# Sixteen of eighteen expert passes through memory: the tail of a mixture-of-experts layer fed by one-hot products

## The chip, the cores and the metric

One Trainium2 chip, one of its cores. The time is the device time of one launch in microseconds. The kernel before took 1016.87 us, the median of three runs from 1016.44 to 1018.44.

## The reference, cut to what matters

One decoder layer for 520 tokens (512 of a prompt, 8 samples), model width 1024, all in float32. Attention, convolution and the first layer norm give x. Then:

```
ffn = hier_moe(x)      # router takes 2 of 32 experts for each token, gates g0, g1
                       # expert e: (silu(x @ w_gate[e]) * (x @ w_up[e])) @ w_down[e]
                       # ffn = g0 * y(expert 0) + g1 * y(expert 1)
x   = layer_norm(ALPHA * x + ffn, ln2_g, ln2_b)
ple = sigmoid(x @ w_ple_gate) * (p @ w_ple_proj)
x   = x + rms_norm(ple, ple_norm_g)
```

## The kernel before, in words

The program gives each engine its own instruction list; the engines meet at semaphores, and each of them runs its list in order. SP and GpSimd (POOL) issue most DMAs.

**Expert passes.** The 1040 routed rows (520 tokens, two experts each) are spread over blocks of CAP = 64 rows, one block for each expert, a second one for up to four experts, and further blocks only if the rows need them (the overflow loop; its body does not run in this trace). A pass works on a pair of blocks, 128 slots. There are NPASS = 18 passes over EPAIRS = 16 pairs of experts; pairs 3 and 4 are passed twice. For pass p GpSimd gathers 128 rows of x from x_scratch with an indirect DMA (L2222), TensorE turns them (rows_in, L1191), multiplies them with the pair's gate and up weights (gate_up, L1200) and, one pass later, the hidden rows with the down weights (down, L1220). ScalarE and VectorE copy one half each of the result from PSUM banks 6 and 7 to yb (rows_out, L1490 and L2084), and GpSimd scatters it to y_scratch by an indirect DMA (scatter, L2229): row k*T + t holds the result of token t's k-th expert. Slots without a token carry an index out of bounds.

**Weights.** Three slots in the arena hold the weights of three pairs. Pair k goes to slot k % 3, once the gate/up product of the last pass of pair k-3 is done (L670), its down weights once that pass's down product is done (L676). LAST_USE[k] is the last pass of pair k; the last pairs 13, 14 and 15 are used in passes 15, 16 and 17. Behind the last weights SP waits for pass 15 and loads the norm rows (L691) and w_plg (L693, 4 MB) into the slot of pair 13, then for pass 16 and loads x from x_scratch into fx (L697).

**Tail.** SP waits until all scatters have landed (L712) and loads both results of each tile to yl (L716). The tokens are five tiles, ROWS = 128, 128, 128, 128, 8, taken in the order ORDER2 = 0, 4, 1, 2, 3. ScalarE scales x by ALPHA (scaled, L1513). For each tile VectorE adds the two results times their gates (front, L2113, two instructions) and normalises (norm, L1887 to L1896); TensorE turns the tile (turn_x2, L1260); ScalarE copies it (turned, L1524); TensorE multiplies it with w_plg, 16 products over k and h (L1285, the last tile at L1293); ScalarE takes the sigmoid; VectorE multiplies with x1, which holds p @ w_ple_proj (gated, L2123), and with ple_norm_g (L2127), and adds (last, L2138). Tile 4 with its eight rows is done by narrow (L541): four products of 32 rows of w_plg's k side by side in the array, whose parts VectorE copies out (L2150) and narrow_sum (L547) adds up. front(0) waits for the norm rows and w_plg as well (s_plg, L2142).

## Time and profile before

| | us |
|---|---|
| median of three runs | 1016.87 |
| profiled execution, its time | 1018.54 |
| its span | 1016.8 |
| TensorE busy | 943.9 (93%) |
| VectorE busy | 415.8 (41%) |
| ScalarE busy | 244.0 (24%) |
| GpSimd busy | 94.6 (9%) |
| DMA, mean | 240 GB/s |

Positions are microseconds from the start of the span. PE is TensorE's matrix work, PEld its loading of the stationary side, DVE is VectorE, ACT ScalarE, POOL GpSimd, SP the sync engine. A float32 product shows as two matrix instructions. In a row for a stretch stand: from and to, its length, busy time and number of instructions of PE, PEld, DVE, ACT and POOL, TensorE's granted clock as a share of full speed, the share of time that the 16 DMA engines were busy, and GB/s. In a row for a group: line, engine, operation, output and input with shapes, count, then busy time in us, mean ns of one, and the idle time before them with what ended it. In a timeline: start, duration, engine, line, operation, count, and in brackets the idle time before with what ended it. In a row for a DMA queue: packets, MB, and the time of its packets as a share of 16 engines over the stretch. Engine names with a q stand for the engine's sequencer.

### The profile page before, as it was taken

To read this page: it belongs to the slowest core of one execution; us is meant where nothing else is said; L and a number is where in the kernel's file an instruction comes from. 1 tells how busy PE (TensorE), PEld (TensorE's weight loads), DVE (VectorE), ACT (ScalarE), POOL (GpSimd) and SP (SyncE) were. 2 spreads that over 40 slices of the span, in tenths; PEclk is the share of its full clock that TensorE was granted. 3 is DMA by queue.
4 is the path that set the end of the run, shared out by engine and by line. 5 is a ranking of instruction groups with operands and counts; after the bars stand their busy time and mean duration, and the time that the engine had idled before them with its cause. 6 is when DMAs were issued, how large, how long until landed. Compare 5 with 4: busy or idle time off the path is not lost.

```text
span 1016.8 us, 13801 instructions
## 1 busy us (share of the span) xinstructions
PE 943.9 (93%) x5204; PEld 563.9 (55%) x5204; DVE 415.8 (41%) x924; ACT 244.0 (24%) x517; POOL 94.6 (9%) x143
## 2 busy tenths in 40 slices
PE   7999998999999999999999999789999998980996
PEld 6777776777777755656678545543333332320442
DVE  0211379556533236686632342471112111113673
ACT  0122121032144014665720000121111110112344
POOL 0111211211212100000000000011111111110000
PEclk9999998999999988999999999799999998995899
DMA  9866796997987600011124971528999999997001
GB/s 377 298 238 238 276 332 221 307 328 281 317 296 246 238 27 19 28 36 40 63 89 145 415 310 41 228 73 343 424 420 424 422 424 424 424 409 293 1 22 63
DMA packets 62372, 244.11 MB, mean 240 GB/s; under 512 B 10865, under 2 KB 11634, under 8 KB 53090
## 3 DMA queue, kind: packets, MB, share of 16 engines
q1 hardware_dynamic: 43970, 189.07, 47.7%
q0 software_dynamic: 13152, 35.28, 9.6%
q10 hardware_dynamic: 5184, 18.88, 5.1%
q8 instruction: 42, 0.69, 0.3%
q14 instruction: 24, 0.20, 0.1%
HBM read 239.72 MB, written 14.87 MB: 250 GB/s over the span
## 4 chain that ended last, share of the span: by engine, by line
PE 72%; DMA 13%; DVE 9%; ACT 2%; issue 2%; SPq 1%; DVEq 0%; POOLq 0%; ACTq 0%
PE ps L775 16%; DMA arena<-in_wexp 9%; PE ps L1200 9%; PE ps L1131 5%; PE ps L1089 5%; PE ps L1285 4%; PE ps L1220 3%; PE ps L944 3%; PE ps L768 3%; PE ps L863 3%; PE ps L834 3%; DMA arena<-in_state 2%; PE ps L968 2%; DVE arena L1767 2%; PE ps L908 1%
## 5 line engine op out<-in xcount | busy, mean ns | idle before, releaser
L775 PE MATMUL ps<-arena 128*128 128x260 f32 x960 | 224.0, 389 | 6.3 <-DMA arena<-in_w 6.3
L775 PEld LDWEIGHTS ps<-arena 128*128 128x128 f32 x960 | 181.0, 192 | 41.7 <-issue 8.5
L1200 PE MATMUL ps<-arena 128*64 128x512 f32 x576 | 131.6, 610 | 9.8 <-DMA arena<-in_wexp 8.3
L1200 PEld LDWEIGHTS ps<-arena 128*64 128x64 f32 x576 | 42.9, 140 | 86.1 <-issue 84.1
L1619 DVE SCALAR_TENSOR_TENSOR arena<-arena,vec 128x512 f32<-128x512 f32 x120 | 81.7, 745 | 0.0
L2188 POOL DMA_DIRECT2D arena<-in_kv x96 | 51.8, 540 | 278.5 <-issue 272.4
L1220 PE MATMUL ps<-arena 128*64 128x512 f32 x288 | 67.4, 611 | 2.7 <-DMA arena<-in_wexp 2.0
L2074 DVE TENSOR_TENSOR arena<-ps,arena 128x256 f32<-128x256 f32 x18 | 7.6, 425 | 136.1 <-ACT arena L1484 136.1
L1131 PE MATMUL ps<-arena 128*128 128x512 f32 x128 | 56.1, 595 | 0.0
L1089 PE MATMUL ps<-arena 128*128 128x260 f32 x224 | 49.3, 382 | 0.0
L1089 PEld LDWEIGHTS ps<-arena 128*128 128x128 f32 x224 | 42.6, 190 | 6.5
L1285 PE MATMUL ps<-arena 128*128 128x512 f32 x96 | 44.0, 615 | 1.2 <-ACT arena L1524 1.2
L1220 PEld LDWEIGHTS ps<-arena 128*64 128x64 f32 x288 | 20.0, 139 | 38.0 <-issue 37.0
L1131 PEld LDWEIGHTS ps<-arena 128*128 128x128 f32 x128 | 23.9, 190 | 29.9 <-issue 29.9
L944 PE MATMUL ps<-arena 128*128 128x128 f32 (+3 forms) x128 | 40.3, 460 | 0.0
L1484 ACT ACTIVATE arena<-ps 128x256 f32<-128x256 f32 x18 | 6.9, 384 | 134.7 <-PE ps L1200 134.7
L1401 ACT ACTIVATE arena<-arena,nb 128x128 f32<-128x128 f32 (+1 forms) x64 | 36.0, 562 | 2.1
L1626 DVE TENSOR_REDUCE peak<-ps 128x1 f32<-128x512 f32 x16 | 11.0, 690 | 61.2 <-PE ps L838 61.2
L2084 DVE COPY arena<-ps 128x512 f32<-128x512 f32 x18 | 12.5, 692 | 56.5 <-PE ps L1220 56.5
L863 PE MATMUL ps<-arena 128*32 128x256 f32 x512 | 32.7, 398 | 3.1 <-DVE arena L1638 3.1
L2222 POOL DMA_INDIRECT arena<-x_scratch,idx x20 | 20.3, 1015 | 161.3 <-PE ps L1191 125.7
L1783 DVE CUSTOM_DVE_ANT_0 arena<-ps,con 128x128 f32<-128x128 f32 (+1 forms) x64 | 28.1, 487 | 12.7 <-PE ps L944 12.5
(309 smaller groups left out, 1124.0 us busy)
## 6 DMA issues: line engine op xcount, KB each, us to landing
arena<-in_wexp SPq DMA_DIRECT2D x32, 2048.0 KB, 23.4
arena<-in_kv SPq DMA_DIRECT2D x160, 272.0 KB, 8.5
arena<-in_wexp SPq DMA_DIRECT2D x32, 1024.0 KB, 25.9
arena<-in_kv POOLq DMA_DIRECT2D x96, 272.0 KB, 7.0
arena<-in_w ACTq DMA_DIRECT2D x36, 512.0 KB, 6.9
arena<-in_wo SPq DMA_DIRECT2D x8, 512.0 KB, 3.7
arena<-in_w_out SPq DMA_DIRECT2D x4, 1024.0 KB
arena<-in_w_plg SPq DMA_DIRECT2D x8, 512.0 KB
```

The costliest lines, as they stand in the source:

```text
L768: y = mm(ps[:, b + h, 0:TH], w[:, KC * (j % 2) + k], aT[:, k, h * TH:(h + 1) * TH], start=(k == 0), stop=(k == KC - 1))
L775: y = mm(ps[:, b + h, 0:TH], w[:, k], xT[:, k, h * TH:(h + 1) * TH], start=(k == 0), stop=(k == KD - 1))
L863: y = mm(ps[32 * bb:32 * bb + 32, 7, 0:KVL], pts[:, s, u * P + 32 * bb:u * P + 32 * bb + 32], kvr[:, s, bb, u, 2 * P + 32:REC], start=(u = ...
L944: y = mm(ps[:, bank, c0:c0 + (i + 1) * P], qT[:, p % 4, x, i * P:(i + 1) * P], kT[:, s, x, 0:(i + 1) * P], start=True, stop=True)
L1089: y = mm(ps[:, 2 * s + h, 0:TH], wo[s][:, k], oT[:, k, h * TH:(h + 1) * TH], start=(k == 0), stop=(k == KD - 1))
L1131: y = mm(ps[:, b + h, :], mixT[:, k, t * P:(t + 1) * P], wbig[:, k, h * 512:(h + 1) * 512], start=(k == 0), stop=(k == KD - 1))
L1200: y = mm(ps[64 * x:64 * x + 64, 2, :], xgT[:, k, 64 * x:64 * x + 64], wx[slot][:, x, k * 512:(k + 1) * 512], start=(k == 0), stop=(k == KD ...
L1220: y = mm(ps[64 * x:64 * x + 64, 6 + h, :], htT[:, c, 64 * x:64 * x + 64], wx[slot][:, x, o0:o0 + 512], start=(c == 0), stop=(c == 1))
L1285: y = mm(ps[:, b + h, :], fbT[:, u % 2, k], plg[:, k, h * 512:(h + 1) * 512], start=(k == 0), stop=(k == KD - 1))
L1401: av(q, q, ACT.Exp, bias=nb[:, x, i:i + 1], scale=SCALE, accum_out=rs[:, x, i:i + 1]).then_inc(s_ex, 1)
L1619: y = v.scalar_tensor_tensor(out=aT[:, c, 0:NPR], in0=win, scalar=wt, in1=aT[:, c, 0:NPR], op0=ALU.mult, op1=ALU.add)
L2188: pool.dma_start(rec[:, n % 2, SPN + j], a["kv"][bass.ds(pg, 1)].rearrange("a p n -> (a p) n")).then_inc(s_kvp[n % 2], 16)
```

## The change

The last two passes (DIRECT = 2) are no longer scattered. VectorE builds a 0/1 matrix for each of them, one row for a slot and one column for a token, and TensorE multiplies it with the pass's rows in yb, which gives the pass's contribution to each tile in PSUM (direct). The other 16 passes (NVIA) still go through y_scratch; since tokens of the last passes leave holes there, ScalarE's queue first fills y_scratch with zeros. The gates are written to a new tensor gate_scratch, and an indirect DMA for each pass brings the gate of each slot (slot_gates); rows_out multiplies by it while it copies. The gates are divided by ALPHA and epsilon by its square, so that x itself is no longer scaled. GpSimd adds both results from memory to x for four tiles, VectorE for the first one; VectorE then adds what PSUM holds. The product with ple_norm_g moves to GpSimd for four tiles. Tile 4 is no longer done by narrow: it takes 16 ordinary products. The places in the arena change: w_plg and the norm rows go to the slot of pair 14, x to that of pair 13. Each engine reads the overflow count before the passes and skips the loop as a whole when it is zero. Not shown: the same idea inside the overflow loop, which is not run, new semaphores and buffers.

```diff
+DIRECT = 2
+NVIA = NPASS - DIRECT
+ACOLS = (T + CAP - 1) // CAP * CAP
+A_HOT = A_PLT
+assert A_HOT + DIRECT * ACOLS <= A_EXT
+A_FX = A_W1
+A_YL = {0: A_FX + TILES * D, 1: A_FX + (TILES + 2) * D, 4: A_FX + (TILES + 4) * D}
+A_OY = A_FX + (TILES + 6) * D
+A_PLG = A_W2
+A_ROWS = A_W2 + 8192
+A_YL[2] = A_ROWS + 2 * D
+A_YL[3] = A_YL[0]
...
@@ sync @@
+            sp.dma_start(pgr[:], a["lnrows"][:, 4]).then_inc(s_plw, 16)
+            for k in range(2):
+                sp.dma_start(gd[k * T:k * T + NPR].rearrange("(t p) o -> p (t o)", p=P), gates[:, k, 0:TILES - 1],
+                             allow_slow_non_contiguous=True).then_inc(s_zf, 16)
+                sp.dma_start(gd[k * T + NPR:(k + 1) * T], gates[0:NS, k, TILES - 1:TILES]).then_inc(s_zf, 16)
...
+            def load_x(u):
+                t = ORDER2[u]
+                sp.dma_start(fx[0:ROWS[t], t], x1d[t * P:t * P + ROWS[t]]).then_inc(s_yl[u], 16)
+            def load_results(u):
+                t = ORDER2[u]
+                n = ROWS[t]
+                for k in range(2):
+                    sp.dma_start(yl[t][0:n, k], ybd[k * T + t * P:k * T + t * P + n]).then_inc(s_yl[u], 16)
             sp.wait_ge(m.y, LAST_USE[EPAIRS - 3] + 1)
+            for u in range(TILES):
+                sp.wait_ge(s_x1[u], 16)
+            for u in range(3):
+                load_x(u)
+            for x in range(2):
+                sp.wait_ge(s_yw[x], 16 * NVIA // 2)
+            for u in range(3):
+                load_results(u)
+            sp.wait_ge(m.y, LAST_USE[EPAIRS - 2] + 1)
             for k in range(2):
                 sp.dma_start(ln2r[:, k], a["lnrows"][:, 2 + k]).then_inc(s_plg, 16)
             for k in range(KD):
                 sp.dma_start(plg[:, k], a["w_plg"][:, k]).then_inc(s_plg, 16)
-            sp.wait_ge(m.y, LAST_USE[EPAIRS - 2] + 1)
-            for u, t in enumerate(ORDER):
-                sp.wait_ge(s_x1[u], 16)
-                sp.dma_start(fx[0:ROWS[t], t], x1d[t * P:t * P + ROWS[t]]).then_inc(s_fxl, 16)
-            sp.wait_ge(s_r, R_STEPS)
+            load_x(3)
+            load_results(3)
+            load_x(4)
+            sp.wait_ge(s_hot, 3 * DIRECT + 2)
+            load_results(4)
...
             overflow(sp, blocks, weights)
-            sp.wait_ge(s_ovd, 1)
-            for x in range(2):
-                sp.wait_ge(s_yw[x], 16 * NPASS // 2)
-            for u, t in enumerate(ORDER2):
-                n = ROWS[t]
-                for k in range(2):
-                    sp.dma_start(yl[0:n, t, k], ybd[k * T + t * P:k * T + t * P + n]).then_inc(s_yl[u], 16)
...
@@ tensor @@
+            def direct(u):
+                t, b = ORDER2[u], (0, 2, 6, 6, 6)[u]
+                n = ROWS[t]
+                if u == 0:
+                    pe.wait_ge(s_hot, 3 * DIRECT)
+                if u >= 3:
+                    pe.wait_ge(s_hf, HF_STEPS * (u - 1) + 2)
+                for i in range(DIRECT):
+                    if u == 0:
+                        pe.wait_ge(m.ya, NVIA + i + 1)
+                        pe.wait_ge(m.yd, NVIA + i + 1)
+                    for h in range(2):
+                        y = mm(ps[0:n, b + h, :], hot[:, i, t * P:t * P + n], yb[:, (NVIA + i) % 2, h * 512:(h + 1) * 512],
+                               start=(i == 0), stop=(i == DIRECT - 1))
+                        if i == DIRECT - 1:
+                            y.then_inc(s_dp, 1)
...
+            for u in range(3):
+                direct(u)
+            turn_x2(0)
             pe.wait_ge(s_plg, 16 * (KD + 2))
-            turn_x2(0)
             for u, t in enumerate(ORDER2):
-                b = 2 * (u % 2)
+                b, n = 2 * (u % 2), ROWS[t]
                 pe.wait_ge(s_hc, 2 * (u + 1))
-                if u >= 2 and u != 3:
+                if u >= 2:
                     pe.wait_ge(s_hg, u - 1)
-                if u == 1:
-                    narrow(6, lambda k: fbT[:, 1, k, 0:32], plg).then_inc(s_np, 1)
-                elif u < TILES - 1:
+                if u < TILES - 1:
                     for k in range(KD):
-                        if k == KD // 2 and u == 0:
-                            turn_x2(1)
-                        if k == KD // 2 and u == 2:
-                            pe.wait_ge(s_npc, 1)
-                            narrow_sum(2, nparts, 1).then_inc(s_h, 1)
-                            turn_x2(3)
-                        if k == KD // 2 and u == 3:
-                            turn_x2(4)
-                        if k == 0 and u == 3:
-                            pe.wait_ge(s_hg, 2)
+                        if k == KD // 2 and u >= 1:
+                            turn_x2(u + 1)
                         for h in range(2):
-                            y = mm(ps[:, b + h, :], fbT[:, u % 2, k], plg[:, k, h * 512:(h + 1) * 512],
+                            y = mm(ps[0:n, b + h, :], fbT[:, u % 2, k, 0:n], plg[:, k, h * 512:(h + 1) * 512],
                                    start=(k == 0), stop=(k == KD - 1))
                     y.then_inc(s_h, 1)
                     if u == 0:
-                        turn_x2(2)
+                        turn_x2(1)
+                    if u in (0, 2):
+                        direct(3 + u // 2)
...
@@ scalar @@
+            act.dma_start(ybd, a["zeros"]).then_inc(s_zf, 16)
...
+                act.wait_ge(s_gs[s], 16 * (p // 2 + 1))
+                b = PASS[p][0]
+                av(yb[:, s, 0:512], ps[:, 6, :], ACT.Copy, scale=gsl[:, b:b + 1]).then_inc(m.ya, 1)
+            act.wait_ge(s_r, R_STEPS)
+            blocks = act.value_load(ovi[0:1, 16:17], min_val=0, max_val=OVB)
...
-            def scaled(u):
-                t = ORDER2[u]
-                n = ROWS[t]
-                av(fx[0:n, t], fx[0:n, t], ACT.Copy, scale=ALPHA).then_inc(s_g0, 1)
...
@@ vector @@
+                dve.wait_ge(s_gs[s], 16 * (p // 2 + 1))
+                b = PASS[p][0]
+                v.tensor_scalar(yb[:, s, 512:1024], ps[:, 7, :], gsl[:, b:b + 1], None, ALU.mult).then_inc(m.yd, 1)
+            def one_hot(out, i, col, sem, done):
+                n = ACOLS // CAP
+                o3 = out.rearrange("p (j c) -> p j c", c=CAP)
+                v.tensor_copy(tok[:, i:i + 1], col).then_inc(sem, 1)
+                dve.wait_ge(sem, done + 1)
+                v.tensor_scalar(tok9[:, i], con[:, CEID:CEID + n], -float(CAP), tok[:, i:i + 1], ALU.mult, ALU.add).then_inc(sem, 1)
+                dve.wait_ge(sem, done + 2)
+                v.tensor_tensor(o3, con[:, CEID:CEID + CAP].unsqueeze(1).to_broadcast([P, n, CAP]),
+                                tok9[:, i].unsqueeze(2).to_broadcast([P, n, CAP]), ALU.is_equal).then_inc(sem, 1)
+            def summed_first(u):
+                t = ORDER2[u]
+                n = ROWS[t]
+                dve.wait_ge(s_yl[u], 48)
+                for k in range(2):
+                    v.tensor_tensor(fx[0:n, t], fx[0:n, t], yl[t][0:n, k], ALU.add).then_inc(s_hot, 1)
+                    dve.wait_ge(s_hot, 3 * DIRECT + k + 1)
...
+                if p == NVIA // 2:
+                    dve.wait_ge(s_pp, TILES)
+                    for i in range(DIRECT):
+                        b = PASS[NVIA + i][0]
+                        one_hot(hot[:, i], i, idx[:, b:b + 1], s_hot, 3 * i)
+            summed_first(0)
...
             def front(u):
                 t, b = ORDER2[u], HF_STEPS * u
                 n = ROWS[t]
                 x = fx[0:n, t]
-                dve.wait_ge(s_yl[u], 32)
-                dve.wait_ge(s_g0, u + 1)
-                y = yl[0:n, t]
-                for k in range(2):
-                    v.scalar_tensor_tensor(out=x, in0=y[:, k], scalar=gates[0:n, k, t:t + 1], in1=x,
-                                           op0=ALU.mult, op1=ALU.add).then_inc(s_hf, 1)
-                    dve.wait_ge(s_hf, b + k + 1)
+                pb = (0, 2, 6, 6, 6)[u]
+                if u == 0:
+                    dve.wait_ge(s_hot, 3 * DIRECT + 2)
+                else:
+                    dve.wait_ge(s_acp, 2 * u)
+                for h in range(2):
+                    dve.wait_ge(s_dp, 2 * u + h + 1)
+                    v.tensor_tensor(x[:, h * 512:(h + 1) * 512], x[:, h * 512:(h + 1) * 512], ps[0:n, pb + h, :],
+                                    ALU.add).then_inc(s_hf, 1)
+                dve.wait_ge(s_hf, b + 2)
                 norm(n, x, s_hf, b + 2, s_hr, u + 1, ln2r[:, 0], ln2r[:, 1])
 
             def gated(u):
...
-                dve.wait_ge(s_pm, u + 1)
-                if u >= 1:
-                    dve.wait_ge(s_fy, u)
-                v.tensor_tensor(pz[0:n], q, pgr[0:n], ALU.mult).then_inc(s_pzd, 1)
...
             front(2)
             gated(0)
-            dve.wait_ge(s_np, 1)
-            v.tensor_copy(nparts, ps[:, 6:8, :].rearrange("p h n -> p (h n)")).then_inc(s_npc, 1)
+            front(3)
             last(0)
-            front(3)
             gated(1)
+            front(4)
             last(1)
-            front(4)
             gated(2)
...
@@ gpsimd @@
+            pool.wait_ge(s_zf, 80)
+            def slot_gates(p):
+                b = block_of(p)
+                gp.indirect_dma_start(gsl[:, b:b + 1], None, gd, bass.IndirectOffsetOnAxis(ap=idy[:, b:b + 1], axis=0),
+                                     bounds_check=2 * T - 1, oob_is_err=False).then_inc(s_gs[p % 2], 16)
+            slot_gates(0)
             for p in range(NPASS):
+                if p + 1 < NPASS:
+                    slot_gates(p + 1)
                 if p + 4 < NPASS + 2:
                     gather(p + 4)
-                scatter(p)
-            pool.wait_ge(s_r, R_STEPS)
+                if p < NVIA:
+                    scatter(p)
...
+            def summed(u):
+                t = ORDER2[u]
+                n = ROWS[t]
+                pool.wait_ge(s_yl[u], 48)
+                for k in range(2):
+                    gp.tensor_tensor(fx[0:n, t], fx[0:n, t], yl[t][0:n, k], ALU.add).then_inc(s_acp, 1)
+                    pool.wait_ge(s_acp, 2 * u + k - 1)
+            def weighted(u):
+                n = ROWS[ORDER2[u]]
+                pool.wait_ge(s_pm, u + 1)
+                if u >= 1:
+                    pool.wait_ge(s_fy, u)
+                gp.tensor_tensor(pz[0:n], sg[0:n, u % 2], pgr[0:n], ALU.mult).then_inc(s_pzd, 1)
+            pool.wait_ge(s_plw, 48)
+            for u in range(1, TILES):
+                summed(u)
+            for u in range(TILES - 1):
+                weighted(u)
```

## Rows read from the trace of the kernel before

**Rows 1.** Engines by stretch: 360 to 390 and 700 to 760 us.

```profile
360.00:390.00 30.00, 27.93 (x204) 17.28 (x203) 13.67 (x40) 7.09 (x20) 0.00 (x0) 0.82 0.08 23
700.00:760.00 60.00, 60.00 (x294) 21.64 (x292) 10.73 (x21) 7.93 (x16) 10.14 (x10) 1.00 1.01 424
```

**Rows 2.** Groups by line and form, 686 to 898 us: TensorE's expert products.

```profile
L1200 PE MATMUL ps<-arena 128*64 128x512 f32 x532 | 121.0, 607 | 8.8 <-DMA arena<-in_wexp 8.3 <-ACT arena L1480 0.5
L1220 PE MATMUL ps<-arena 128*64 128x512 f32 x256 | 60.2, 613 | 2.0 <-DMA arena<-in_wexp 2.0
```

**Rows 3.** Chain of waits, 912 to 942 us: start, duration, what.

```profile
914.94 0.70 DVE arena L2084
...
916.49 6.91 DMA y_scratch<-arena,idy
...
923.86 7.96 DMA arena<-y_scratch
...
932.05 1.30 DVE arena L2113
...
939.09 1.95 PE ps L1260 x8
...
941.06 1.09 ACT arena L1524 x2
```

**Rows 4.** Chain of waits, 939 to 1010 us: TensorE's part.

```profile
942.20 8.85 PE ps L1285 x16
...
951.63 7.06 PE ps L1285 x16
...
959.57 3.61 PE ps L541 x32
...
973.77 13.73 PE ps L1285 x32
...
995.25 13.75 PE ps L1293 x32
```

**Rows 5.** Timeline of SP, its DMA issues from 894 us on.

```profile
894.51 0.83 SPq L691 DMA_DIRECT2D arena<-in_lnrows  x2
895.38 11.77 SPq L693 DMA_DIRECT2D arena<-in_w_plg  x8
910.15 2.72 SPq L697 DMA_DIRECT2D arena<-x_scratch  x5
923.47 4.40 SPq L716 DMA_DIRECT2D arena<-y_scratch  x10
```

**Rows 6.** Timeline, 664 to 692 us: routing's last step, first gate/up product.

```profile
679.74 0.17 DVE L2064 TENSOR_TENSOR gates<-gates,arena 128x5 f32<-128x5 f32 x1
...
682.42 7.09 PE L1200 MATMUL ps<-arena 128*64 128x512 f32 x32 [1.05 <-DVE arena L2070]
```

**Rows 7.** DMA, software queue: 880 to 898 us, then 686 to 690 us.

```profile
q0 software_dynamic: 437, 0.15, 3.3%
...
q0 software_dynamic: 17, 0.00, 1.0%
```

**Rows 8.** Timeline of VectorE, 914 to 916 us: last PSUM copy.

```profile
914.94 0.69 DVE L2084 COPY arena<-ps 128x512 f32<-128x512 f32 x1 [3.76 <-PE ps L1220]
```

**Rows 9.** Engines by stretch, around TensorE's idle time.

```profile
898.00:910.00 12.00, 12.00 (x48) 4.02 (x48) 0.42 (x1) 0.38 (x1) 0.00 (x0) 0.86 1.01 411
...
915.00:917.00 2.00, 0.00 (x0) 0.00 (x0) 0.63 (x1) 0.54 (x1) 0.51 (x1) 1.00 1.04 408
917.00:919.00 2.00, 0.00 (x0) 0.00 (x0) 0.00 (x0) 0.64 (x1) 0.47 (x1) 0.84 1.00 398
919.00:921.00 2.00, 0.00 (x0) 0.00 (x0) 0.00 (x0) 0.84 (x2) 0.00 (x0) 0.50 0.64 260
```

**Rows 10.** Timeline of TensorE, 568 to 600 us: narrow_sum with eight columns.

```profile
578.20 1.88 PE L547 MATMUL ps<-arena,con 128*8 128x512 f32 x4
```

**Rows 11.** Timeline of GpSimd, 342 to 346 us: four copies.

```profile
342.90 2.29 POOL L2203 COPY arena<-arena 64x512 f32<-64x512 f32 x4 [12.05 <-PE ps L863]
```

125 lines of the change are left out of this document (74 added, 51 removed).

## Prediction

> **What bounds the kernel now.** I read the stages first: busy time of each engine in stretches of the span [rows 1]. From 700 to 900 us the DMA engines stand at a share of 1.01 and some 424 GB/s: the expert weights bound that stage, while TensorE is busy too. The groups of TensorE there [rows 2] say how tight: of the whole stage it waited 8.3 us for gate and up weights and 2.0 us for down weights. The two resources are nearly level, but DMA never rests, so each microsecond of added DMA work arrives at the end of the stage.
>
> Then the chain of waits behind the last down product [rows 3]. The product ends near 914.9; the scatter of the last pass lands 6.91 us after its issue, the load of tile 0's results takes 7.96 us more, VectorE sums and normalises from 932.05, and TensorE resumes only at 939.09 with turn_x2(0): 24.2 us idle. From there to 1009.0 the chain is TensorE [rows 4]: five tiles of the product with w_plg, with few gaps. So there are two currencies: when turn_x2(0) starts, and how much TensorE work stands between it and the last product. SP's issues [rows 5] say what releases the tail's loads.
>
> **The change part by part.** All positions below are in the profiled execution (1018.54 us, span 1016.8), 1.7 us above the median; I carry the difference over to the median of 1016.87.
>
> *Start of the expert passes.* Four engines read the overflow count before the passes and wait for the routing's last step. It ends at 679.9, the first gate/up product starts at 682.42 [rows 6], so this is covered; without cover it costs up to 0.5 us. The two memsets and the table bias are hidden under idle engines. The zeroing of y_scratch (4.26 MB, issued by ScalarE when attention begins) meets DMA engines almost free, share 0.08 [rows 1]: 0, and 20 us (8.5 MB read and written at 424 GB/s) if they were full.
>
> *Gates through memory.* SP queues about 1040 four-byte writes behind the last expert weights it issues at 680; DMA is idle until the next weights at 689.7, so 0 to 2 us, taken as 0. GpSimd then issues 18 gathers of 128 four-byte elements, 2304 packets, nearly all inside the DMA-bound stage. No row shows a packet of exactly this kind. The software queue's packets, most of them under 512 B, took 3.3% of 16 engines over 18 us for 437 packets, 22 ns each, and in a quieter stretch 1.0% of 4 us for 17, 38 ns each [rows 7]. At 22 ns: 2304 x 22 / 16 = 3.2 us; at 38 ns 5.5 us; half as much as the first, 1.5 us, if absent slots are nearly free. I take +3.2, since that row comes from the saturated stage. The gathers are issued a pass ahead (12 us), so the waits in rows_out are covered; scaling inside the PSUM copies keeps their shape (0.69 us for 512 columns, [rows 8]). VectorE's one-hot masks (some 2.5 us) fall in its idle part of pass 9; their cover is over 5 us.
>
> The Trainium skill, "DMA: Bandwidth & Descriptors", Specifications, gives 512 B as the smallest transfer at line rate and says that smaller ones are read, modified and written. The rows agree in sign only: a tiny packet costs time out of proportion to its bytes. By that rule the gathers are no bargain, and its sentence changes no term here.
>
> *The head start.* The last two scatters and their reload leave the chain. What is late next is the load of w_plg and the norm rows. Before, they were issued at 894.5, into the slot of pair 13; now they go to the slot of pair 14 and wait for pass 16's down product, which is done at 910.15, where SP's next issue stands [rows 5]. front(0) still waits for all of them. Bytes queued from 897.8 on: down weights 2.1, x of three tiles 1.1, results of three tiles 2.1, norm rows and w_plg 5.2, in all 10.5 MB; at 410 GB/s, the rate of 898 to 910 [rows 9], 25.7 us, so 923.5. A bound from below is 910.15 + 12.4 = 922.6. From above: tile 0's 1 MB of results took 7.96 us where the rate alone wants 2.6, so up to 5.4 more: 928.9. I take 2.3 for the landing: 925.8. summed_first(0) and direct(0) are done by then (last copies out at 915.6, four one-hot products 3.4 us). front(0) loses two sums of 1.30 from memory's results and gains two from PSUM of 0.69; the rest took 939.09 - 932.05 - 2.64 = 4.4 us. So 5.8 us, and turn_x2(0) starts at 931.6 instead of 939.09: -7.5.
>
> *TensorE's work behind it.* A matrix instruction of 512 columns has a pitch of 0.43 us, two for each fp32 product: 32 take 13.73 [rows 4]. Added: (a) tile 4, eight rows, was done packed, 32 instructions in 3.61 us, and narrow_sum, 1.88; now it is an ordinary product of 16 over k and h. Are eight stationary columns cheaper? No: narrow_sum's own four instructions with 128x8 took 1.88, 0.45 each, like wide ones [rows 10]. So 13.73 - 3.61 - 1.88 = +8.2. (b) direct(3) and direct(4) stand between the products: 4 products each, 8 instructions, 3.43 us, together +6.9. direct(0) to (2), 10.3 us, lie in the idle gap, 915.7 to 926. (c) The stall in front of narrow_sum (about 0.7) goes; turn_x2(1) moves out of the first product with the same work; other handoffs hide under direct(3). Summed anew: transpose 1.95 and copy 1.15 as now, product 15.9 (8.85 + 7.06), turn and direct 4.0, then three times 14.8, direct 3.4, last 13.7: 84.5 us against 1009.0 - 939.1 = 69.9. So +14.6.
>
> VectorE and GpSimd must keep up. VectorE loses 2.6 and 1.2 us a tile. direct(4) ends near 987.5, front(4) 5.8 later at 993.4; turn_x2(4) is wanted at 994.4, half way through product 3. It fits by 1 us. If late, TensorE stands still by that much. GpSimd's sums: a copy of 512 elements took 0.57 us [rows 11], so a two-input sum of 1024 lies between 1.2 and 2.4 us; eight are 19 us at most, done before direct(3) at 952.
>
> Sum: -7.5 + 14.6 + 3.2 = +10.3, so 1028.8 for the profiled execution and **1027.2** for the median.
>
> **The rivals.** (B) *VectorE and GpSimd block each other.* As sums run on GpSimd beside front(0), each of VectorE's two instructions with two SBUF inputs may wait for one GpSimd sum of up to 2.4 us: +4.9, 1032.1. No overlap of such instructions is in the trace. The Trainium skill, "SBUF — State Buffer", SBUF: two separate sides, has this as a rule: the shared port pair is locked for the whole instruction. It speaks against moving sums there; no row here shows it.
>
> (C) *No head start: the change does not do what it says.* The tail's weights land so late that turn_x2(0) starts at 939 as now: the change then has only moved the wait. 14.6 + 3.2 = +17.8, 1034.7. For it: landing 7.96 us for 1 MB; against it: 13 us are there for 5.2 MB at 410 GB/s.
>
> (D) *TensorE stays at its upper clock.* The granted clock was 1.00 up to 917, 0.84 over 917 to 919 and 0.50 (1.2 GHz) after it, some 3.5 us idle [rows 9]. The restart cost 8.85 - 7.06 + 0.9 = 2.7 us. If direct(0) to (2) end later or the weights land at 923.5, the gap shrinks under that: -2.3 - 2.7, 1022.2.
>
> (E) *Not slower.* Eight stationary columns do cost a quarter after all, so that tile 4's product takes 3.6 us: it decides at that one product, -10.1, 1017.1. Rows 10 speak against it. With (D) on top it would be 1012.1, the only faster outcome I can build.
>
> **How the numbers follow.** Forecast 0.50, with its own range 1023 to 1032 (packets 1.5 to 5.5 us, landing 923.5 to 928.9); (B) 0.12; (C) 0.10; (D) 0.17; (E) 0.06; (E) with (D) or something unseen 0.05. A measurement of this kernel can tell about 0.2%, 2 us, from no change. Faster 0.05, same 0.06, slower 0.89. The range 1020.0 to 1034.5 leaves out (E), the faster case and half of (C).
>
> **What would show it.** Head start: first turn_x2 at about 931.6 plus 3.2, released by VectorE, and front(0) released by w_plg's load. Tail work: about 84.5 us from it to the last product, with 32 instructions for tile 4 in 13.7 us and two blocks of one-hot products of 3.4 us between tiles. Packets: the last gate/up product, at 897.96 before, starts near 901, with a longer wait for weights. (B): GpSimd sums over 2.5 us beside VectorE instructions longer than 1.3. (D): the granted clock at 1.00 in the first product. The prediction is wrong if the start of turn_x2(0) is before 928, if tile 4's product is short, or if the expert stage does not lengthen.

## The result, and the profile after

The changed kernel takes 1034.51 us (median of four runs, 1032.24 to 1037.04), the kernel before 1017.60 beside it (1016.44 to 1018.44): ratio 1.0168, 95% interval 1.0134 to 1.0202. It is slower by 16.9 us, where 10.3 had been forecast, and lies just above the range's upper end of 1034.5. The profiled execution of the changed kernel took 1032.37, its span is 1030.7.

Three stretches of the two profiles carry the difference. In each kernel I take the start of the first gate/up product, the start of the last one, the first transpose of the tail (turn_x2(0)) and the end of the last product:

| us | before | after | after, once more |
|---|---|---|---|
| first gate/up product | 682.4 | 677.2 | 683.4 |
| expert stage, to the last gate/up product | 215.5 | 221.1 | 220.6 |
| from there to turn_x2(0) | 41.1 | 40.1 | 39.8 |
| tail, to the end of the last product | 69.9 | 84.5 | 85.8 |
| end | 1009.0 | 1022.8 | 1029.6 |

The first line is not the change's: granted clocks differ from execution to execution at the start of attention. The stretches 370 to 380 and 390 to 400 of the changed kernel (columns as in [rows 1]), first in its first profile, then in its second:

```profile
370.00:380.00 10.00, 9.77 (x40) 5.54 (x39) 9.24 (x27) 3.21 (x13) 0.00 (x0) 1.00 0.99 341
390.00:400.00 10.00, 10.00 (x57) 6.49 (x57) 7.12 (x28) 8.90 (x30) 0.00 (x0) 1.00 0.14 46
```

```profile
370.00:380.00 10.00, 10.00 (x35) 5.79 (x35) 6.64 (x20) 0.45 (x3) 0.00 (x0) 0.71 0.92 319
390.00:400.00 10.00, 10.00 (x48) 6.55 (x48) 5.04 (x20) 5.06 (x16) 0.00 (x0) 0.85 0.12 46
```

Same code, clock 1.00 in one and 0.71 and 0.85 in the other, and 6 us between their first gate/up products. The kernel before had 0.72 and 0.86 there, and 0.84 and 0.98 in another profile (the one of its variant below), so neither level belongs to the change. So I compare stretches, not positions, and the remaining three lines say where the 17 us are: some 5 in the expert stage, 15 in the tail, less a head start of 1 instead of 7.5.

The tail, timeline of TensorE (the answer to [rows 4]):

```profile
938.34 1.97 PE L1329 MATMUL ps<-con,arena 128*128 128x128 f32 x8 [4.20 <-DVE arena L1957]
941.57 15.49 PE L1346 MATMUL ps<-arena 128*128 128x512 f32 x32 [1.27 <-ACT arena L1586]
...
957.59 3.70 PE L1317 MATMUL ps<-arena 128*128 128x512 f32 x8
961.22 7.03 PE L1346 MATMUL ps<-arena 128*8 128x512 f32 x16
968.18 1.09 PE L1329 MATMUL ps<-con,arena 128*128 128x128 f32 x8
969.20 14.10 PE L1346 MATMUL ps<-arena 128*8 128x512 f32 x32
...
990.88 3.60 PE L1317 MATMUL ps<-arena 128*128 128x512 f32 x8
```

L1317 is direct, L1329 turn_x2, L1346 the product with w_plg. Once it has begun, TensorE has no gap worth the name, and its blocks are those of the sum: direct(3) and direct(4) at 3.7 and 3.6, tile 4's product with eight stationary columns (128*8, the 16 at 961.22 and half of the 32 behind them) as long as any other. A group can run across two tiles, so its 14.10 is two halves.

Ahead of the tail, the chain of waits (the answer to [rows 3]; L738 and L740 issue the norm rows and w_plg):

```profile
908.80 0.35 SPq L738
...
914.90 15.91 DMA arena<-in_w_plg
930.81 0.02 issue
930.84 1.30 DVE arena L2219 x2
...
935.11 3.18 DVE arena L1957
938.29 0.04 issue
938.34 1.98 PE ps L1329 x8
```

The scatter and the reload of results are gone from it. In their place stands the load of w_plg: it lands at 930.81, 22.0 us behind pass 16's down product (908.77) and 32.6 behind the start of the last gate/up product (898.25), and VectorE's first norm, which waits for it, comes after. VectorE and GpSimd in that stretch (timelines of each; L2167 is summed_first, L2149 its half of rows_out, L2376 GpSimd's sums):

```profile
915.02 6.65 DVE L2167 TENSOR_TENSOR arena<-arena 128x1024 f32<-128x1024 f32 x2 [5.13 <-DMA arena<-y_scratch]
921.71 0.75 DVE L2149 TENSOR_SCALAR arena<-ps,gsl 128x512 f32<-128x512 f32 x1
930.84 1.28 DVE L2219 TENSOR_TENSOR arena<-arena,ps 128x512 f32<-128x512 f32 x2 [8.37 <-DMA arena<-in_w_plg]
```

```profile
912.57 4.75 POOL L2376 TENSOR_TENSOR arena<-arena 8x1024 f32<-8x1024 f32 x2 [13.89 <-DMA arena<-y_scratch]
918.17 5.71 POOL L2376 TENSOR_TENSOR arena<-arena 128x1024 f32<-128x1024 f32 x2 [0.86 <-DMA arena<-y_scratch]
```

VectorE's two sums take 3.3 us each beside GpSimd's, and the last rows leave PSUM only behind them.

The expert stage, TensorE's groups from 686 to 898 (the answer to [rows 2]):

```profile
L1240 PE MATMUL ps<-arena 128*64 128x512 f32 x512 | 116.5, 608 | 12.4 <-DMA arena<-in_wexp 11.9 <-ACT arena L1544 0.5
```

The wait ahead of the last gate/up product ends at 898.25 and falls out of this window; with it TensorE waits 15.2 us for gate and up weights in the whole stage, and not at all for down weights, instead of 8.3 and 2.0 [rows 2]: 4.9 more, nearly all of the stage's 5.

### The profile page after: what moved, and what is told of

The parts are those of the page before. It is cut to its first block, busy times and chain, and to the rows that moved or that the text cites. A ratio compares the mean times of both kernels' runs of the same rounds, so it can differ in the third digit from the quotient of the medians.

```text
span 1030.7 us, 13814 instructions
## 1 busy us (share of the span) xinstructions
PE 963.5 (93%) x5240; PEld 568.4 (55%) x5240; DVE 418.6 (41%) x928; ACT 240.6 (23%) x512; POOL 142.5 (14%) x172
## 4 chain that ended last, share of the span: by engine, by line
PE 71%; DMA 14%; DVE 9%; ACT 2%; issue 2%; SPq 1%; DVEq 0%; ACTq 0%
PE ps L815 16%; DMA arena<-in_wexp 10%; PE ps L1240 9%; PE ps L1346 6%; PE ps L1171 5%; PE ps L1129 5%; PE ps L808 3%; PE ps L1260 3%; PE ps L984 3%; PE ps L903 3%; PE ps L874 3%; DMA arena<-in_state 2%; PE ps L1008 2%; DVE arena L1828 2%; DMA arena<-in_w_plg 2%
## 5 line engine op out<-in xcount | busy, mean ns | idle before, releaser
L1240 PE MATMUL ps<-arena 128*64 128x512 f32 x576 | 132.3, 613 | 17.6 <-DMA arena<-in_wexp 15.2
L1346 PE MATMUL ps<-arena 128*128 128x512 f32 (+1 forms) x128 | 57.7, 607 | 1.3 <-ACT arena L1586 1.3
L1171 PE MATMUL ps<-arena 128*128 128x512 f32 x128 | 56.1, 595 | 0.0
L1346 PEld LDWEIGHTS ps<-arena 128*128 128x128 f32 (+1 forms) x128 | 21.3, 170 | 34.8 <-issue 34.8
```

The costliest lines, as they stand in the source:

```text
L1171: y = mm(ps[:, b + h, :], mixT[:, k, t * P:(t + 1) * P], wbig[:, k, h * 512:(h + 1) * 512], start=(k == 0), stop=(k == KD - 1))
L1240: y = mm(ps[64 * x:64 * x + 64, 2, :], xgT[:, k, 64 * x:64 * x + 64], wx[slot][:, x, k * 512:(k + 1) * 512], start=(k == 0), stop=(k == KD ...
L1346: y = mm(ps[0:n, b + h, :], fbT[:, u % 2, k, 0:n], plg[:, k, h * 512:(h + 1) * 512], start=(k == 0), stop=(k == KD - 1))
```

## The experiments

The kernel before took 1017.7 to 1017.9 in the median beside every run, so I give times and the ratio. "Head" is the time from the end of pass 16's down product to turn_x2(0): 29.0 in the kernel before (27.2 in its variant below), 29.6 and 27.6 in the two profiles of the changed one. It has to be read with care, because the last gate/up product stands ahead of that end and took from 7.1 to 10.0 us, by the clock that it was granted. The start of that product, where the last expert weights have landed, is the steadier landmark. From there, in us:

| | w_plg landed | turn_x2(0) |
|---|---|---|
| kernel before, its variant | | 41.1, 40.5 |
| changed kernel, two profiles | 32.6, 32.3 | 40.1, 39.8 |
| rest of the loads later | 32.4 | 38.0 |
| VectorE makes the sums | 32.3 | 37.9 |
| own semaphore | 32.7 | 35.6 |
| together, two profiles | 32.8, 32.5 | 28.1, 27.8 |
| together, w_plg first | 30.9 | 28.8 |

**The changed kernel once more.** No edit.

> The changed kernel itself, once more, as the base for the others. In its first profile the stretch from 360 to 395 us ran at a granted clock of 1.00 where the kernel before had fallen to 0.72, and reached the output projection 4.5 us earlier. Theory 'clock by chance': this stretch is fast in some executions and slow in others, and the times lie in two groups, near 1032 and near 1037. Rival 'brought by the change' (ScalarE's queue filling y_scratch with zeros there): every profile shows the fast stretch.

1034.92 us, ratio 1.0167 (1.0129 to 1.0204): the result stands. Stage 220.6, head 27.6, tail 85.8. VectorE at the start of front(0):

```profile
936.32 1.28 DVE L2219 TENSOR_TENSOR arena<-arena,ps 128x512 f32<-128x512 f32 x2 [10.89 <-PE ps L1317]
```

The row names direct as what ended the wait, but front(0) needs only direct(0), and direct's 20 instructions from 925.57 to 936.31 go on with direct(1) and direct(2). Of the 20, direct(0) has only the first four; the last load of w_plg was issued at 920.5 and took 15.8 us to land, which is 936.3. So w_plg decides here too, 20.1 us behind pass 16's product.

**The rest of the tail's loads later.**

```diff
             for k in range(KD):
                 sp.dma_start(plg[:, k], a["w_plg"][:, k]).then_inc(s_plg, 16)
+            sp.wait_ge(s_plg, 16 * (KD + 2))
             load_x(3)
             load_results(3)
             load_x(4)
```

> Only edit: SP issues the loads of x and results of the last two tiles when w_plg has landed, instead of right behind it. Theory 'shared queue': w_plg (5.2 MB with the norm rows) lands late, 22.0 us behind its first issue, because 3.1 MB queued behind it are served beside it; it should land in 17 to 18 us, VectorE's front of the first tile start 4 to 5 us earlier, and the time fall by 4 to 5 us. Rival 'own bytes': landing is set by the transfer itself and by the DMA engines that lag; no change in the landing, time within 1 us.

1035.48 us, ratio 1.0175 (1.0138 to 1.0212): no gain. The landing did not move either. It comes 18.9 us behind pass 16's product, but 32.4 behind the start of the last gate/up product, as in the changed kernel (32.6 and 32.3); the first figure is smaller only because that product took 10.0 us here instead of 7.1 and 8.8. In a profile whose queue is untouched (the one without one-hot products of the last two tiles, below) it is 18.8 as well. So the recorded rival "own bytes" holds, and not the theory. What the profile does show is a norm of 5.6 us instead of 7.5, since no sum of GpSimd ran beside it. Where the time goes until w_plg lands at 934.63 is in the stretches:

```profile
904.00:908.00 4.00, 4.00 (x12) 1.33 (x10) 0.00 (x0) 0.00 (x0) 0.00 (x0) 0.50 0.90 351
908.00:912.00 4.00, 4.00 (x20) 1.40 (x18) 0.00 (x0) 0.00 (x0) 0.00 (x0) 0.97 0.63 220
912.00:916.00 4.00, 4.00 (x20) 1.29 (x16) 0.67 (x2) 0.62 (x2) 0.00 (x0) 1.00 1.00 344
...
928.00:934.63 6.63, 5.35 (x13) 1.62 (x10) 0.00 (x0) 0.00 (x0) 0.00 (x0) 1.00 0.58 230
```

From 902.25 to 934.63 the DMA engines moved 10.8 MB, which at 410 GB/s is 26.4 us. The three stretches up to 916 fall short of that rate by 3.1 us' worth of bytes, the last one by 2.9: 32.4 in all. In the last stretch the DMA share is 0.58: part of the 16 engines are done while others still have packets. In the changed kernel the engines move later loads in that time (12.0 MB up to the landing), and w_plg lands no later for it. Of the eight loads of w_plg the first seven land some 1.3 us apart, the eighth 2.9 us behind the seventh here and 3.1 there.

**VectorE makes the sums.** GpSimd's `summed` goes; VectorE does them in front(u).

```diff
-                    dve.wait_ge(s_acp, 2 * u)
+                    dve.wait_ge(s_yl[u], 48)
+                    for k in range(2):
+                        v.tensor_tensor(x, x, yl[t][0:n, k], ALU.add).then_inc(s_acp, 1)
+                        dve.wait_ge(s_acp, 2 * u + k - 1)
...
-            for u in range(1, TILES):
-                summed(u)
```

> Only edit: VectorE instead of GpSimd adds the results of tiles 1 to 4 of the order, just in front of adding what PSUM holds. Theory 'GpSimd and VectorE block each other': the two sums of the first tile on VectorE (3.31 us each) and the last instruction of the first norm (3.18 us) fall to about 1.23 and 1.28 us; the first transpose of the tail comes 1.9 us earlier, time -1.9 us. Rival 'own length': they stay long, and as VectorE has 2.5 us more for each tile the time stays or rises by up to 2 us.

1034.73 us, ratio 1.0174 (1.0137 to 1.0212). The same two instructions, and the one after which the rows leave PSUM, in VectorE's timeline:

```profile
913.56 2.49 DVE L2167 TENSOR_TENSOR arena<-arena 128x1024 f32<-128x1024 f32 x2 [4.58 <-DMA arena<-y_scratch]
916.09 0.75 DVE L2149 TENSOR_SCALAR arena<-ps,gsl 128x512 f32<-128x512 f32 x1
929.66 1.28 DVE L2222 TENSOR_TENSOR arena<-arena,ps 128x512 f32<-128x512 f32 x2 [12.83 <-DMA arena<-in_w_plg]
```

2.49 for two instead of 6.65, the rows out at 916.8 instead of 922.5, and VectorE then stands 12.8 us until w_plg lands, at 929.66. The mutual blocking is real, but while w_plg decides only the last instruction of the norm (1.29 instead of 3.18) lies on the chain: turn_x2(0) comes 1.9 to 2.1 us earlier in this profile, which the medians of four runs do not show.

**Who comes first in the queue.** w_plg goes back to the slot of pair 13, x and the results of the tail to that of pair 14, and SP issues them in that order; summed_first moves behind the last rows_out.

```diff
-A_FX = A_W1
+A_FX = A_W2
...
-A_PLG = A_W2
+A_PLG = A_W1
```

> Edit: the places of w_plg with the norm rows and of x with the results are exchanged, so that w_plg is loaded behind pass 15 as in the kernel before, and x and the results behind pass 16; the first tile's sums come behind VectorE's last PSUM copy. Theory 'the load behind pass 16 is the bound': now 1.6 MB of the first tile are the last thing that its front waits for, which land near 920; front of the first tile starts near 923 instead of 930.8, time -7 to -8 us. Rival 'same bytes': the same 10.5 MB have to land before the front can start, whatever their order; start near 929 to 931, time within 2 us.

1038.15 us, ratio 1.0207 (1.0170 to 1.0245): no gain, and 3 us more in the median than the changed kernel beside it, with intervals that overlap. In VectorE's timeline, now another load is the last one:

```profile
930.01 2.49 DVE L2166 TENSOR_TENSOR arena<-arena 128x1024 f32<-128x1024 f32 x2 [12.89 <-DMA arena<-y_scratch]
```

w_plg was issued from 900 on, the results of the first tile from 911.9, and they land at 930.0, 29.0 us behind the start of the last gate/up product instead of w_plg's 32.6. These 3.6 us are lost again: the two sums (2.49, and 0.95 until front(0) starts) now lie behind the landing, so that front(0) starts at 933.45, 32.5 behind the landmark, and two instructions of its norm take 3.4 and 3.2 us beside GpSimd's sums. An earlier slot for one load moves the wait to the load behind it.

**Tile 4 packed again.** narrow, narrow_sum and nparts come back for tile 4, direct(3) stands behind narrow_sum in the middle of the third tile's product, and turn_x2 and last(0) go back to their old places.

```diff
...
+                if u == 1:
+                    pe.wait_ge(s_hf, HF_STEPS * 2 + 2)
+                    narrow(6, lambda k: fbT[:, 1, k, 0:32], plg).then_inc(s_np, 1)
...
```

> One part of the change is undone: tile 4's product is packed again (the eight contraction blocks of its columns side by side, then one summing product), where the change made it an ordinary product of 32 instructions. The two one-hot products of tiles 3 and 4 stay in the tail. In the profile of the changed kernel the ordinary product of tile 4 takes 13.7 us and the tail from the first transpose to the last product 84.5 us. The prediction put the packed form at 8.2 us less. If that step is right, the tail takes about 77 us and the time is about 8 us below the changed kernel's 1034.5, near 1026.5. Rival: something else ends the tail (the norms and gates of VectorE, the products' own order), then the tail still takes 82 to 85 us and the time stays at 1031 to 1035.

1027.83 us, ratio 1.0115 (1.0086 to 1.0144): 6.7 us less, and the tail is 76.4 us. TensorE's timeline has 3.64 for the 32 packed instructions and 1.88 for the four that sum them. The step of 8.2 us holds (84.5 to 85.8, less 76.4, is 8.1 to 9.4).

**No way through memory for the gates.** Writes, gathers and their waits left out; every row leaves PSUM times 1.0.

```diff
-                sp.dma_start(gd[k * T:k * T + NPR].rearrange("(t p) o -> p (t o)", p=P), gates[:, k, 0:TILES - 1],
-                             allow_slow_non_contiguous=True).then_inc(s_zf, 16)
-                sp.dma_start(gd[k * T + NPR:(k + 1) * T], gates[0:NS, k, TILES - 1:TILES]).then_inc(s_zf, 16)
...
-                    slot_gates(p + 1)
```

> The changed kernel without its gates' way through memory: the gates are not written to memory, the 18 indirect gathers of one gate a row and the waits for them are left out, and every row leaves PSUM times 1.0 instead of its gate. So the results carry no gates; the work on all engines is otherwise the same. Theory: the gathers cost the expert stage what it gained, 219.2 to 221.1 us in the changed kernel and its variants against 215.5 before (first to last gate/up product). Without them the stage takes about 215.5 and the time is 3 to 5 us lower, near 1030.5; the last gate/up products wait for DMA some 8 us in all instead of 12 to 15. Rival: the stage is longer because rows now leave PSUM by a multiplication with a scalar operand, or because the first passes wait for the routing's writes of other kinds; then the stage stays at 219 to 221 us and the time within 1 us of 1034.5.

1032.17 us, ratio 1.0145 (1.0109 to 1.0180). Stage 215.3, DMA waits of the gate/up products 8.4 in all, both as in the kernel before. So scaling in the copies out of PSUM costs nothing, and memory's part of the change is 3.5 to 5.8 us of stage (against 218.8 to 221.1 in the eight profiles with writes and all gathers); of it 2.3 show in the time.

**Writes without gathers.** Only the gathers and the waits for them left out; rows leave PSUM times 1.0.

```diff
-            slot_gates(0)
...
-                if p + 1 < NPASS:
-                    slot_gates(p + 1)
```

> The changed kernel with the four writes of the gates to memory and the wait for them kept, but none of the 18 gathers: every row leaves PSUM times 1.0, so the results carry no gates. Without writes and gathers the stage from first to last gate/up product took 215.3 us, with both 218.8 to 221.1. In the profile with both, memory moves 49 GB/s at 688 to 692 and 334 at 692 to 696; without both, 156 and 424. Theory 1 (the writes cost most: over a thousand packets of single gates stand ahead of the expert weights): the stage takes 217 to 219 us, and the rate at 688 to 696 stays low. Theory 2 (the gathers cost it): the stage takes 215.3 to 216 us.

1034.90 us (1030.62 to 1036.13), ratio 1.0164 (1.0131 to 1.0198). The stage takes 217.8 us, 2.3 to 2.5 more than without either, and the rate at 688 to 696 is low, 33 and then 119 GB/s: theory 1. One profile can't size it, though, since two profiles of one and the same kernel with these writes and two gathers (the combined one below) have stages of 217.5 and 220.7. What differs between them is when the expert weights begin to flow. Stretches from 10 to 14 us behind the start of the first gate/up product: without the writes, then with the writes alone, then the second profile of the combined kernel:

```profile
691.71:695.71 4.00, 4.00 (x21) 1.55 (x18) 0.00 (x0) 0.00 (x0) 0.00 (x0) 1.00 1.02 435
```

```profile
693.26:697.26 4.00, 4.00 (x21) 1.56 (x18) 0.00 (x0) 0.00 (x0) 0.00 (x0) 1.00 0.75 262
```

```profile
687.73:691.73 4.00, 4.00 (x21) 1.56 (x18) 0.00 (x0) 0.00 (x0) 0.00 (x0) 1.00 0.46 49
```

In the three profiles without the writes (two of them of the kernel before and its variant) the rate there is 424 to 435 GB/s, and the stage 215.3 to 215.6. In the twelve with them it is 49 to 303, and on the whole the stage grows as it falls, from 217.5 (303) to 220.7 and 221.1 (49 and 70). Counting packets of 512 bytes and more, the first MB has moved 11.8 to 11.9 us behind the product's start without the writes and 13.8 to 16.9 with them: 2 to 5 us of delay. Once the weights flow, the eight profiles with all gathers move 421 GB/s from 700 to 890, the seven without 423, which is 0.9 us over that time. The packets of 696 to 896, queue q0, first of the kernel before, then of the changed one:

```profile
q0 software_dynamic: 4457, 7.50, 10.0%
```

```profile
q0 software_dynamic: 4931, 7.45, 10.1%
```

474 packets more for 15 gathers, 32 each, not the 128 each that the forecast counted. So all gathers together take about 1 us of the stage by the rate. The later start comes with the writes: 2.4 us with the writes alone, in the one profile of them, and 2 to 5 with at least two gathers beside them. Whether the first gathers add to it in the slower executions is not shown.

**The one-hot products of the last two tiles.**

```diff
-                        y = mm(ps[0:n, b + h, :], hot[:, i, t * P:t * P + n], yb[:, (NVIA + i) % 2, h * 512:(h + 1) * 512],
+                        w = 512 if u < 3 else 8
+                        y = mm(ps[0:n, b + h, 0:w], hot[:, i, t * P:t * P + n], yb[:, (NVIA + i) % 2, h * 512:h * 512 + w],
```

> The changed kernel, in which the one-hot products of the last two tiles in the tail (two blocks of 8 instructions, 3.6 and 3.4 us in its profile) take 8 columns instead of 512; the results of the last two passes are so left out for nearly all columns of those tiles. The rest is untouched. By the prediction these two blocks cost 6.9 us of TensorE's tail: the tail goes from 84.5 to 85.8 us down to about 78 and the time by 6 to 7 us, to about 1028. Rival: an instruction of 8 columns costs nearly what one of 512 costs, because its weight load stays: then the tail falls by less than 3 us.

1028.70 us, ratio 1.0126 (1.0097 to 1.0156), 5.8 us less; the tail is 79.7. Two rows of TensorE's timeline:

```profile
957.17 1.06 PE L1318 MATMUL ps<-arena 128*128 128x8 f32 x8
...
987.82 0.95 PE L1318 MATMUL ps<-arena 128*128 128x8 f32 x8
```

Two blocks of 3.6 to 3.7 are now 1.0 each: 5.3 less, and the tail is 4.8 and 6.1 shorter than in the two profiles of the changed kernel. With the 2.0 that stay, the blocks' cost of 7 us is what the forecast had. Eight *moving* columns are cheap (0.13 us an instruction), eight *stationary* ones are not, as the tail above shows.

**A semaphore of its own for the norm's rows.** VectorE needs the two rows of the second norm, not w_plg, but both counted on s_plg.

```diff
-                sp.dma_start(ln2r[:, k], a["lnrows"][:, 2 + k]).then_inc(s_plg, 16)
+                sp.dma_start(ln2r[:, k], a["lnrows"][:, 2 + k]).then_inc(s_ln2, 16)
...
-            dve.wait_ge(s_plg, 16 * (KD + 2))
+            dve.wait_ge(s_ln2, 32)
```

> The rows of the second norm get a semaphore of their own, so VectorE's first norm waits for those two rows alone (issued ahead of w_plg) and not for the eight blocks of w_plg; only TensorE waits for w_plg. In the changed kernel VectorE stands until w_plg has landed (930.8 in its profile) and then needs 5.8 to 6.2 us for the first norm, after which come the transposes and the copies ahead of the first product. Theory: what bounds the tail's start is one semaphore for two kinds of data, so the norm, the transposes and the copies (about 11 us from landing to the first product) go under the transfer, and the first product starts about when w_plg has landed: 6 to 10 us less, near 1026.5. Rival: the norm rows and the last one-hot products are themselves late (the rows are spread over the same full queues, and the last rows leave PSUM at about 921.7 because of GpSimd's sums), then the first norm starts only 3 us earlier or less and the time is 1031 to 1034.

1026.29 us (ten runs, 1018.69 to 1029.72), ratio 1.0077 (1.0051 to 1.0103): 8.2 us less for one semaphore. The head is 22.2 us; turn_x2(0) comes 4.3 to 4.5 us earlier behind the last expert weights, and the tail is 82.0 instead of 84.5 and 85.8. That second gain is rival (D)'s: TensorE has no long gap ahead of turn_x2(0), its granted clock is 1.00 over 930 to 946, the transposes take 1.04 instead of 1.97 and the first product 7 us a half. What is late next, in VectorE's timeline:

```profile
916.83 6.08 DVE L2168 TENSOR_TENSOR arena<-arena 128x1024 f32<-128x1024 f32 x2 [2.16 <-DMA arena<-y_scratch]
922.95 0.75 DVE L2150 TENSOR_SCALAR arena<-ps,gsl 128x512 f32<-128x512 f32 x1
926.03 0.69 DVE L2220 TENSOR_TENSOR arena<-arena,ps 128x512 f32<-128x512 f32 x1 [2.33 <-PE ps L1318]
```

Now the blocking by GpSimd counts: its sums stretch VectorE's to 6.08, these hold the last rows in PSUM until 923.7, and direct(0) and the norm wait for them.

**The same edit in the kernel before.**

> The kernel before the change, with the one edit that gave the changed kernel 8 us: the second norm's rows on a semaphore of their own, so that VectorE doesn't wait for w_plg. Theory: in the kernel before, the tail starts when the results of the last pass have come back from memory (asked for at 923.5, well after w_plg at about 911 to 916), so the edit gives nothing: within 1 us of the kernel before. That would show that the head start of the change is real but lies unused behind w_plg's semaphore. Rival: w_plg bounds the start there too; then the edit gives 2 us or more.

1017.29 us (ten runs), ratio 0.9994 (0.9976 to 1.0011): nothing. (The expectation places w_plg's issue at 911 to 916; in this kernel it is at 894 to 906, as [rows 5] have it, which makes it earlier still.) VectorE's first instruction of the tail waits for something else here:

```profile
930.08 2.60 DVE L2114 SCALAR_TENSOR_TENSOR arena<-arena,gates 128x1024 f32<-128x1024 f32 x2 [14.65 <-DMA arena<-y_scratch]
```

The change did take this wait away; what it gained by that lay unused behind the other semaphore.

**Together.** From the changed kernel: tile 4 packed; sums on VectorE, with the gate as scalar of the same instruction, so that only the two direct passes gather gates; the norm's own semaphore; the last rows leave PSUM ahead of summed_first.

```diff
-                    v.tensor_tensor(fx[0:n, t], fx[0:n, t], yl[t][0:n, k], ALU.add).then_inc(s_hot, 1)
+                    v.scalar_tensor_tensor(out=fx[0:n, t], in0=yl[t][0:n, k], scalar=gates[0:n, k, t:t + 1], in1=fx[0:n, t],
+                                           op0=ALU.mult, op1=ALU.add).then_inc(s_hot, 1)
...
-            summed_first(0)
             rows_out(NPASS - 1, 1, 16 * (NPASS // 2 - 1))
+            summed_first(0)
```

> The theories put together: tile 4's product packed, VectorE instead of GpSimd makes the sums, with the gate as scalar in the same instruction, so rows of the passes that go through memory leave PSUM ungated and only the two direct passes gather gates (2 gathers instead of 18), the second norm's rows on a semaphore of their own, and the last rows leave PSUM ahead of the first tile's sum. Compared with the changed kernel: tail 8 us shorter, expert stage 3 to 4 us shorter, start of the tail 6 to 9 us earlier, in all some 17 to 20 us, so 1014 to 1018 against 1034.5, about level with the kernel before (1017) or up to 3 us faster. Rival by which the gains overlap (w_plg's landing bounds the tail's start whatever VectorE does): 1022 to 1024.

1015.29 us (ten runs), ratio 0.9989 (0.9973 to 1.0004); once more, beside the next kernel:

> The combined kernel once more, beside its variant on the same chip: 1014.5 to 1017.

1016.16 us, ratio 0.9994 (0.9975 to 1.0012). Head 15.9 and 15.6, tail 78.8 and 78.5, but stage 217.5 and 220.7: two gathers instead of 18 did not bring the stage back. The time is the expected one, but not for the expected reasons: of 3 to 4 us less in the stage only one profile has any (3.1 to 3.6), and the start of the tail came 12 us earlier and not 6 to 9. In TensorE's timeline w_plg is now the bound, at the right place, the first product:

```profile
926.49 1.09 PE L1331 MATMUL ps<-con,arena 128*128 128x128 f32 x8 [0.30 <-DVE arena L1972]
931.23 9.89 PE L1357 MATMUL ps<-arena 128*128 128x512 f32 x16 [3.65 <-DMA arena<-in_w_plg]
```

**w_plg ahead of the second and third tile's results.**

```diff
-            for u in range(3):
-                load_results(u)
+            load_results(0)
             sp.wait_ge(m.y, LAST_USE[EPAIRS - 2] + 1)
...
+            load_results(1)
+            load_results(2)
             load_x(3)
```

> The combined kernel (1015.3 us) with one more change: the results of the second and third tile of the tail are asked for behind w_plg instead of ahead of it; those of the first tile stay ahead. In the combined kernel's profile w_plg is issued from 911.5, lands at 931.2 behind queues that move 410 GB/s, while the first transposes start at 926.5: TensorE stands 3.7 us, and its first product then runs in 9.9 us instead of 7.1 because the granted clock had fallen to 0.50. Theory: the bytes queued ahead of w_plg set its landing; 1.08 MB fewer ahead (8 and 128 rows of two results, 4 KB each) at 410 GB/s are 2.7 us, and the clock's loss of up to 2.8 us goes in part with the idle time: 3 to 5 us less, 1010.5 to 1012.5. Rival: the transfers share the 16 queues anyhow and the landing is set by the slowest engine, as when only the rest was sent later (no gain there): 1014.5 to 1016.

1014.55 us (twelve runs), ratio 0.9977 (0.9961 to 0.9992): 0.2% faster than the kernel before, with an interval that barely leaves out 1. TensorE's timeline at the same place:

```profile
926.90 1.04 PE L1332 MATMUL ps<-con,arena 128*128 128x128 f32 x8
929.20 7.10 PE L1358 MATMUL ps<-arena 128*128 128x512 f32 x16 [1.27 <-ACT arena L1602]
```

No wait for w_plg, which lands 30.9 us behind the start of the last gate/up product instead of 32.5 to 32.8, and the first half of the first product takes 7.10 instead of 9.89: TensorE idled 1.27 us ahead of it and not 3.65, and its granted clock was 1.00 over 929.2 to 933 where the combined kernel had 0.50 over 931 to 935. The tail is 74.9 instead of 78.5 to 78.8. The time moved by 0.7 and 1.6 us against the two measurements of the kernel without it, less than the 3 to 5 expected: the profile shows the mechanism, the medians bound its worth, and their intervals overlap.

## Why the prediction was wrong, step by step

**TensorE's work in the tail: right.** 84.5 us forecast, 84.48 measured in the first profile, 85.8 in the second. VectorE kept up, as forecast: no gap stands ahead of the last turn_x2. Both terms hold when taken alone: tile 4's form 8.1 to 9.4 us of tail for 8.2, the two one-hot blocks 7.3 us for 6.9. [Rows 10], one group of four instructions, were enough to settle the dearest question.

**The head start: wrong, and with it the number.** The forecast put the landing of w_plg 15.65 us behind pass 16's product, and turn_x2(0) 5.8 us later. Measured: 22.0 and 7.5. By the steadier landmark the landing was forecast 27.8 us behind the start of the last gate/up product (925.8 - 897.96), and came at 32.6 and 32.3. Three things failed: two terms of the sum were mis-sized, and one wait was not questioned.

The landing was put 4.5 to 4.7 us too early. The bytes were right (10.5 MB counted, 10.8 moved where nothing later was in the queue), but the sum took a queue that never runs dry and whose engines finish together. SP stands at the results, whose scatter (issued at 896.3) lands only at 906.1, and with no more than x's load in the queue the rate falls:

```profile
904.00:908.00 4.00, 4.00 (x22) 1.56 (x19) 0.42 (x1) 0.38 (x1) 0.00 (x0) 1.00 0.61 224
```

At 410 GB/s these 4 us would have moved 0.74 MB more, 1.8 us. In the experiment that holds the later loads back, such stretches up to 916 cost 3.1 us in all, and the end, where only the slower engines still have packets, 2.9. For part of this no run gives the cause: over 910 to 912 the changed kernel moves 229 GB/s with a DMA share of 1.05. The loads queued behind w_plg are not to blame, since without them it lands no earlier. The forecast had seen the slow end in one load (7.96 us for 1 MB) and took less than half of it, 2.3 of 5.4, as its term; even the whole, 928.9, is 30.9 behind the landmark. (The bound from below, 910.15 + 12.4, goes by 424 GB/s; at 410 the 5.2 MB take 12.7.)

The norm. 7.5 us instead of 5.8, because one of its instructions ran beside a GpSimd sum (3.17 instead of 1.28); where none ran beside it, the norm took 5.6, so the term was right for that case. Rival (B) had the mechanism, and its price in the norm was 1.9 and not 4.9; what it cost in summed_first, 4.2 us in one profile and 1.5 in the other, was placed nowhere in the forecast, and stayed covered until w_plg was out of the way. The Trainium skill, "SBUF — State Buffer", SBUF: two separate sides, says that a VectorE instruction with two SBUF inputs and a GpSimd instruction that reads SBUF exclude each other for a whole instruction. The trace agrees: 3.3 us for 1.24 of work beside GpSimd instructions of 2.4 to 2.9.

The wait itself. "front(0) still waits for all of them" was read from the code, and the step was left at that: it never asked whether the waiting engine needs what it waits for. That was worth 8.2 us in the changed kernel, as much as packing tile 4 again (6.7 in the median, 8.1 to 9.4 in the tail), and nothing in the kernel before.

Together the head start is 1.0 to 1.3 us (the table's third stretch) instead of 7.5, and -0.6 to 1.4 if it is taken from the end of pass 16's product. Rival (C) gave 1034.7 for this case with a chance of 0.10. Its sum comes true; the wait that it meant, the landing at 939, is not the one found, which is a landing at 930.8 and a norm behind it.

**Gates through memory: the sum too small, the place wrong.** 3.2 us were put down to the gathers and 0 (0 to 2) to the writes. Measured: 3.3 to 5.6 in all, of it 2 to 5 by the later start of the weights (2.4 with the writes alone) and about 1 by the rate with all gathers. A gather moved 32 packets and not 128. The writes did not fit into the idle time ahead of the next weights: these start 2 to 5 us later. That the forecast's 3.2 comes as near the sum as it does is luck, two errors of opposite sign. It misled: with the gathers thought dear, the combined kernel was expected to win back 3 to 4 us of stage by leaving out 16 of them, and the three profiles with two gathers have stages of 217.5 to 220.7, the eight with eighteen 218.8 to 221.1.

**The rivals that fell.** (D) was to save 2.7 us at the restart. It did not: TensorE stands 4.2 us ahead of turn_x2(0) in one profile and 7.5 in the other, and its first transposes take 1.97 us, as before. Its saving appears only once the norm no longer waits for w_plg. (E) falls with tile 4's product at 7.03 us a half.

**The sum.** -1.2 + 15.2 + 5.3 (means of the two profiles, against the stage of 215.5) is 19.3 on the stretches, where the medians differ by 16.9; the rest is in the positions ahead of the expert stage, which differ by 6 us between executions of one and the same kernel.

What stays open: why the kernel without gates, whose stage is 3.5 to 5.8 us shorter, is only 2.3 us faster in the median (four runs, spread over 5 us); why the weights start 2 us later in one execution and 5 in another of one and the same kernel; and which engines are the slow ones at the end of w_plg, and why.

## What to carry to other kernels

When a change takes a wait off the chain, list every semaphore that the freed instruction still waits for, and ask of each whether this engine needs the data behind it; two loads on one counter bind the early consumer to the late load. Where DMA is full, what counts for a load's landing is all bytes queued up to it, plus the time in which the queue ran dry ahead of it, plus some microseconds in which only the slowest engines move; bytes queued behind it did not count here. Take a distance from a landmark that the change leaves alone: here 3 us of "earlier landing" were a slower product ahead of the landmark. A part moved to another way (products for memory, GpSimd for VectorE) is paid on an engine that must be looked up at that very place: here TensorE's tail had no slack, and 15 us of products paid for a wait whose removal gave 1 us as it stood, and 13 (head of 29.0 down to 15.9) only with the other edits.
